# Alternating row halves in two banks, a rounded row of maxima, an earlier weight piece, and two handovers in a two-block transformer kernel

**Trace summary.** The page is one execution under the profiler, slowest core; times in us unless marked ns, Lnnn a source line. Parts: engine busy times, 40 slices in busy tenths (PEclk is TensorE's granted clock), DMA queues, the critical chain, the costliest instruction groups (busy, mean ns, idle before and its releaser), DMA issues.

```text
span 656.0 us, 10871 instructions; the slowest of 8 cores (649.4 to 656.0 us)
## 1 busy us (share of the span) xinstructions
PE 577.0 (88%) x4206; PEld 473.9 (72%) x4206; DVE 424.8 (65%) x795; ACT 322.6 (49%) x584; POOL 39.4 (6%) x53
## 2 busy tenths in 40 slices
PE   3999999999987889999999999899799781967774
PEld 2999999998876689999999888688687440222221
DVE  3888677896576589988888744585633259543342
ACT  5876431775586567656556633465244421211112
POOL 1000000000000000000000000000000004333220
PEclk9999999999989989999999999989799975555555
DMA  8956647244543177988765597459569957999995
GB/s 247 293 167 201 222 149 208 66 129 130 191 129 128 42 202 236 304 285 280 278 200 176 186 306 244 156 176 281 187 193 295 330 178 220 333 346 330 343 329 157
DMA packets 36559, 145.26 MB, mean 221 GB/s; under 512 B 4120, under 2 KB 5528, under 8 KB 32284
## 3 DMA queue, kind: packets, MB, share of 16 engines
q1 hardware_dynamic: 29072, 105.40, 50.6%
q0 software_dynamic: 4752, 33.56, 15.4%
q10 hardware_dynamic: 2684, 5.61, 2.9%
HBM read 144.41 MB, written 1.19 MB: 222 GB/s over the span
## 4 chain that ended last, share of the span: by engine, by line
PE 74%; DMA 11%; DVE 8%; ACT 3%; issue 3%; DVEq 0%; ACTq 0%; POOLq 0%
PE ring L698 13%; PE ring L701 12%; PE ring L702 12%; DMA sb_experts<-experts,sb_area 10%; PE acc L698 6%; PE acc L702 5%; PE acc L701 5%; PE acc L893 4%; PE ring L1080 2%; PE ring L1446 1%; PE acc L1426 1%; PE ring L1019 1%; PE ring L733 1%; PE acc L746 1%; DMA sb_area<-x 1%
## 5 line engine op out<-in xcount | busy, mean ns | idle before, releaser
L1511 ACT ACTIVATE sb_halves<-sb_raw 128x1024 fp32r<-128x1024 f32 x132 | 137.1, 1058 | 106.4 <-PE ring L698 59.6
L2033 DVE TENSOR_TENSOR sb_halves<-sb_raw,sb_halves 128x1024 fp32r<-128x1024 f32 x132 | 157.4, 1223 | 44.4 <-ACT sb_halves L1511 42.5
L698 PE MATMUL ring<-sb_XH,sb_halves 128*128 128x256 f32 x544 | 155.4, 286 | 0.3 <-DVE sb_halves L2033 0.2
L701 PE MATMUL ring<-sb_XL,sb_halves 128*128 128x256 f32 x544 | 153.9, 283 | 0.0
L702 PE MATMUL ring<-sb_XH,sb_halves 128*128 128x256 f32 x544 | 153.9, 283 | 0.0
L698 PEld LDWEIGHTS ring<-sb_XH,sb_halves 128*128 128x128 f32 x544 | 104.3, 192 | 3.2 <-issue 2.9
L701 PEld LDWEIGHTS ring<-sb_XL,sb_halves 128*128 128x128 f32 x544 | 104.3, 192 | 0.0
L702 PEld LDWEIGHTS ring<-sb_XH,sb_halves 128*128 128x128 f32 x544 | 104.3, 192 | 0.0
L1426 PE MATMUL acc<-sb_xrows,sb_row_hot 64*128 64x512 f32 x64 | 38.6, 705 | 36.9 <-DVE sb_area L2631 33.2
L2631 DVE SCALAR_TENSOR_TENSOR sb_area<-sb_experts,acc 128x1024 f32<-128x1024 f32 x28 | 34.1, 1221 | 45.8 <-DMA sb_experts<-experts,sb_area 42.9
L1426 PEld LDWEIGHTS acc<-sb_xrows,sb_row_hot 64*128 64x128 f32 x64 | 16.1, 309 | 63.2 <-DVE sb_area L2631 43.0
(11 more groups left out here) (421 smaller groups left out, 985.0 us busy)
## 6 DMA issues: line engine op xcount, KB each, us to landing
sb_raw<-wstream SPq DMA_DIRECT2D x132, 512.0 KB, 5.2
sb_area<-wstream SPq DMA_DIRECT2D x46, 512.0 KB, 6.8
sb_whole<-wstream SPq DMA_DIRECT2D x14, 512.0 KB, 7.6
sb_area<-gains ACTq DMA_DIRECT2D x3, 512.0 KB, 6.8
sb_area<-mem SPq DMA_DIRECT2D x1, 1024.0 KB, 16.0
sb_area<-consts SPq DMA_DIRECT2D x1, 1024.0 KB, 9.7
relvec<-relrow ACTq DMA_DIRECT2D x1, 1024.0 KB
sb_keys<-keys ACTq DMA_DIRECT2D x1, 1024.0 KB, 11.7
```

The costliest lines, as they stand in the source:

```text
L698: ins = mm(out, w[0], x[0], start=first, stop=False)
L701: mm(out, w[0], x[1], start=False, stop=False)
L1511: A(hi[:, r, :], raw[:, r, :], ACT.Copy).then_inc(S("hi_ready"), 1)
L2033: tt(lo[:, r, :], raw[:, r, :], hi[:, r, :].bitcast(F32), ALU.subtract).then_inc(S("lo_ready"), 1)
```

**Timings so far.**

| what | value |
|---|---|
| median of 3 runs | 657.88 us (657.53 to 686.79) |
| the profiled execution's own time | 657.81 us |
| its span on the slowest core, core 0 | 656.0 us |
| TensorE busy | 577.0 us (88%) |
| VectorE busy | 424.8 us (65%) |
| ScalarE busy | 322.6 us (49%) |
| GpSimd busy | 39.4 us (6%) |
| mean granted TensorE clock, core 0 | 0.893 |
| 60 to 98 us: TensorE busy | 38.0 of 38 us |
| 106 to 120 us: TensorE, VectorE busy | 13.99 and 12.97 of 14 us |
| 492 to 516 us: TensorE busy; DMA | 23.31 of 24 us; 308 GB/s |
| 557 to 656 us: TensorE busy; DMA | 69.22 of 99 us; 307 GB/s |

**Reference program.**

```python
def hgrn2_chunkwise(q, k, log_f, v):            # first block, 4 heads of 64
    ...
        rel = jnp.exp(jnp.where(causal, g[:, :, :, None, :] - g[:, :, None, :, :], NEG_BIG))
        attn = jnp.einsum('bhtk,bhtsk,bhsk->bhts', qc, rel, kc)
def mlstm_chunkwise(q, k, v, i_pre, f_pre):     # first block, 4 heads
    ...
        m_t = jnp.maximum(a, jnp.max(dlog, axis=-1))
        w = jnp.exp(dlog - m_t[..., None]) * jnp.einsum('bhtd,bhsd->bhts', qc, kc)
def hybrid_mixer(...):                          # second block
    ...
    g = jax.nn.sigmoid(merge_logit.astype(jnp.float32)).reshape(B_, S_, N_BRANCH, D_MODEL).astype(h.dtype)
    # the two branches, each times its gate, are summed and multiplied by w_out
def peer_ffn(h, wq, subkeys, u, v):             # second block
    ...
    s1, i1 = lax.top_k(s[:, :, 0], PEER_TOPK)
    s2, i2 = lax.top_k(s[:, :, 1], PEER_TOPK)
    ...
    top_s, pos = lax.top_k(cand, PEER_TOPK)
```

**Modification.** Six edits. Each level, and `hOff`, writes its two heads into two banks in turn instead of one after the other (`hOff` becomes two jobs of the ring, and its fence is gone). The row of maxima is stored in the rounded type, with its rounding error in partitions 32 to 35, and is broadcast with a selector of 36 partitions. In the second block one weight piece is split before the query rows are copied (ScalarE) and before the gates are (VectorE). The two branches are added in PSUM by products with the identity, each as soon as it is gated. The first search of a score list reads the list in its PSUM bank; ScalarE's copy of it is gone.

```diff
@@ -279,7 +279,8 @@
         slot(k)
         level(k - 3)
     slot(11)
-    job(("hOff",), "hg_off")
+    for odd in range(2):
+        job(("hOff", odd), "hg_off")
     job(("mgT",), "mgT_copied")
     job(("mD", 0), "ml_arg")
     job(("mQK", 0), "ml_w")
@@ -487,7 +488,10 @@
         gates_w = split("gates_w", pl, 288)
         oc = hgD
         relv = gain[:, 0:512]
-        sel4 = pl.take(512).rearrange("p (h t) -> p h t", h=4)
+        sel4 = sb("sel4", AREA_AT + pl.at, 512, F32R).rearrange("p (h t) -> p h t", h=4)
+        pl.take(512)
+        mrow = sb("mrow", AREA_AT + pl.at, T, F32R)
+        pl.take(T)
         cqT = t1[:, 0:4]
 
         pl = Place(stage)
@@ -679,14 +683,6 @@
             def done(ins, name):
                 ins.then_inc(bank_ready[JOB[name] % NB], 1)
 
-            fences = [0]
-
-            def fence(ins):
-
-                fences[0] += 1
-                ins.then_inc(S("pe_fence"), 1)
-                pe.wait_ge(S("pe_fence"), fences[0])
-
             def piece(key, k):
 
                 q = 2 * SLOT_AT[key] + k
@@ -1065,20 +1061,21 @@
                 B = 2 ** lv
                 late = slice(B // 2, B) if lv else slice(0, 1)
                 n = P // B * (late.stop - late.start)
-                for odd in range(2):
-                    r = slice(odd * HD, odd * HD + HD)
-                    b = bank(("hG", lv, odd))
-                    for t in range(NT):
-                        for c in range(2):
-                            at = c * T + t * P
+                banks = [bank(("hG", lv, odd)) for odd in range(2)]
+                for t in range(NT):
+                    for c in range(2):
+                        at, k = c * T + t * P, 2 * t + c
+
+                        for odd in range(2):
+                            r = slice(odd * HD, odd * HD + HD)
                             if lv == 0:
                                 ks, qs = hk[r, at:at + P], TT["hq"][r, c, t * P:(t + 1) * P]
                             else:
                                 ks = hgX[r, lv % 2, at:at + P]
                                 qs = ks.rearrange("p (m b) -> p m b", b=B)[:, :, late]
-                            k = 2 * t + c
-                            ins = mm(b[:, k * n:(k + 1) * n], ks, qs, start=True, stop=True)
-                    done(ins, ("hG", lv, odd))
+                            ins = mm(banks[odd][:, k * n:(k + 1) * n], ks, qs, start=True, stop=True)
+                            if k == 3:
+                                done(ins, ("hG", lv, odd))
 
             ML = [(0, [0, 1], slice(0, T)), (0, [2, 3], slice(0, T)), (1, [0, 1, 2, 3], slice(P, T))]
 
@@ -1088,7 +1085,7 @@
                 n = tok.stop - tok.start
                 b = bank(("mD", u))
                 for i, h in enumerate(heads):
-                    ins = mm(b[:, i * n:(i + 1) * n], sel4[:, h, :], gi[:, 6, tok], start=True, stop=True)
+                    ins = mm(b[:, i * n:(i + 1) * n], sel4[0:36, h, :], mrow[0:36, tok], start=True, stop=True)
                 done(ins, ("mD", u))
                 b = bank(("mQK", u))
                 for i in EVEN_ODD[len(heads)]:
@@ -1113,15 +1110,14 @@
             input_slot(11)
 
             pe.wait_ge(S("hg_x"), LV + 1)
-            b = bank(("hOff",))
-            for h in EVEN_ODD[4]:
-                if h == 1:
-                    fence(ins)
+            banks = [bank(("hOff", odd)) for odd in range(2)]
+            for h in range(4):
                 r = slice((h % 2) * HD, (h % 2) * HD + HD)
                 at = (h // 2) * T
-                ins = mm(b[:, h * P:(h + 1) * P], hgX[r, LV % 2, at:at + P], hgX[r, LV % 2, at + P:at + T],
-                         start=True, stop=True)
-            done(ins, ("hOff",))
+                ins = mm(banks[h % 2][:, (h // 2) * P:(h // 2 + 1) * P], hgX[r, LV % 2, at:at + P],
+                         hgX[r, LV % 2, at + P:at + T], start=True, stop=True)
+                if h >= 2:
+                    done(ins, ("hOff", h % 2))
 
             pe.wait_ge(S("ml_rows"), 1)
             b = bank(("mgT",))
@@ -1149,7 +1145,7 @@
                     if t:
                         ins = mm(o, WT[:, 2, h * P:(h + 1) * P], v1[:, 1, h, :], start=False, stop=True)
                 done(ins, ("mO", t))
-            pe.wait_ge(S("hg_off"), 1)
+            pe.wait_ge(S("hg_off"), 2)
             for t in range(NT):
                 b = bank(("hO", t))
                 for h in range(4):
@@ -1358,8 +1354,14 @@
             attended_T(1, on)
             branch(1)
 
-            pe.wait_ge(S("merged"), 1)
-            quarters_T(("mT",), mg[:, 0, :])
+
+            b = bank(("mT",))
+            for br in range(2):
+                pe.wait_ge(S("merged"), br + 1)
+                for h in range(2):
+                    ins = mm(b[:, h * P:(h + 1) * P], mg[:, br, h * P:(h + 1) * P], ident, start=br == 0 and h == 0,
+                             stop=br == 1 and h == 1)
+            done(ins, ("mT",))
             pe.wait_ge(S("mT_ready"), 1)
             pe.wait_ge(S("merge_sigmoid"), 2)
             for c in range(KC):
@@ -1404,7 +1406,7 @@
                 done(ins, ("ps", h))
 
             pe.wait_ge(S("u_ready"), 1)
-            pe.wait_ge(S("merged"), 1)
+            pe.wait_ge(S("merged"), 2)
             query(0, 0, 2)
             done(squares_sum(bank(("ssum",)), 1), ("ssum",))
             query(0, 2, KC)
@@ -1785,6 +1787,7 @@
                     ins = A(dst[:, t, :], b[:, t, :], ACT.Copy, scale=rstd_x[:, t:t + 1])
                 link(ins, "bank_taken_act")
 
+            pieces(1)
             b = got(act, ("fqT",))[:, 0:4 * TO].rearrange("p (g c t) -> p g c t", g=NG, c=2)
             act.wait_ge(S("key_zero"), 2)
             for c in range(2):
@@ -1792,7 +1795,7 @@
                     r, m = slice(e * HD, (e + 1) * HD), slice((2 * c + e) * TO, (2 * c + e + 1) * TO)
                     ins = A(qpad.rearrange("p (g c) m -> p g c m", g=NG)[r, :, c, m], b[r, :, c, :], ACT.Copy)
             link(ins, "bank_taken_act")
-            pieces(2)
+            pieces(1)
             exponents(FOX)
             scaled_rows(("fv", 0), fv[:, :, 0:256])
             through(act, ("cw1", 1), 1)
@@ -1858,8 +1861,6 @@
                 link(A(pqr[:, h, :], acc[:, h, 1 - h, 0:QC], ACT.Copy, scale=rstd_u), "pq_rows")
                 b = got(act, ("pqT", h))[:, 0:2 * P].rearrange("p (k m) -> p k m", k=2)
                 link(A(qlist[:, 2 * h:2 * h + 2, :], b, ACT.Copy), "pq_turned")
-                b = got(act, ("ps", h))[:, 0:2 * NKEY].rearrange("p (k n) -> p k n", k=2)
-                link(A(ps[:, 2 * h:2 * h + 2, :], b, ACT.Copy), "ps_copied")
                 if h == 0:
                     for n in range(2):
                         b = got(act, ("xeR", n))[0:TO]
@@ -1889,8 +1890,8 @@
             G = nc.gpsimd
             link = stepper(pool, "pool_step")
 
-            link(G.memset(sel4, 0.0), "row_zero")
-            link(G.memset(gi[:, 6, :], 0.0), "row_zero")
+            link(G.memset(sel4.bitcast(F32), 0.0), "row_zero")
+            link(G.memset(mrow.bitcast(F32), 0.0), "row_zero")
             for z in (mkz, akz):
                 ze = z.rearrange("p (c e) t -> p c e t", e=2)
                 link(G.memset(ze[HD:P, :, 0, :], 0.0), "pad_zero")
@@ -2174,7 +2175,9 @@
             feed(("T1", 0))
             link(tt(lbw[:, 0:2], C("lb", 0, 2), C("lb", 0, 2), ALU.subtract))
             dve.wait_ge(S("row_zero"), 2)
-            link(V.tensor_copy(sel4[0:4], ident[0:4, 0:4].unsqueeze(2).to_broadcast([4, 4, P])))
+            for r in (slice(0, 4), slice(32, 36)):
+                ins = V.tensor_copy(sel4[r], ident[r, r].unsqueeze(2).to_broadcast([4, 4, P]))
+            link(ins)
             normed(memr, rms)
 
             row = [gi[0:4, k, :] for k in range(8)]
@@ -2211,7 +2214,9 @@
             link(tt(row[2], row[0], row[4], ALU.subtract))
             link(V.memset(row[7], 0.0))
             link(V.tensor_tensor_scan(row[5], row[7], row[2], 0.0, ALU.max, ALU.max))
-            link(ts(row[6], row[5], -1.0, None, ALU.mult))
+
+            link(ts(mrow[0:4], row[5], -1.0, None, ALU.mult))
+            link(stt(out=mrow[32:36], in0=row[5], scalar=-1.0, in1=mrow[0:4].bitcast(F32), op0=ALU.mult, op1=ALU.subtract))
             link(tt(row[7], row[4], row[5], ALU.add), "ml_rows")
 
             def exponents(lv):
@@ -2289,7 +2294,9 @@
                     row_copy(n - 10)
 
             row_copy(2)
-            link(V.tensor_copy(hgA[:, 2], got(dve, ("hOff",)).rearrange("p (h t) -> p h t", h=4)), "hg_off")
+            for odd in range(2):
+                b = got(dve, ("hOff", odd))[:, 0:2 * P].rearrange("p (h t) -> p h t", h=2)
+                link(V.tensor_copy(hgA[:, 2, odd::2], b), "hg_off")
             link(V.tensor_copy(rc.rearrange("p q t h -> p (q t h)"), got(dve, ("mgT",))[:, 0:16]), "mgT_copied")
             ML = [(0, [0, 1], T), (0, [2, 3], T), (1, [0, 1, 2, 3], P)]
 
@@ -2492,7 +2500,6 @@
```

(21 more changed lines are left out.)

**Predicted.** TensorE was taken to set the pace where most of the change acts. Savings of 5 + 0.6 + 1.5 + 2.2 + 0.4 + 0.3 = 10 us, less 1.5 us, gave 649.5 us, range 645 to 656.

**Outcome.** The changed kernel takes 647.83 us (median of 4 runs, 647.32 to 648.96), the kernel before 657.70 us beside it. The profiled execution took 647.75 us, its span on the slowest core, now core 1, is 645.9 us. TensorE is busy for 568.9 us instead of 577.0. In the first four experiments the chip held the clock of most cores down, also for the kernel before (687.23 us), so their whole times are not compared and they are read stage by stage on the cores that kept their clock.

A forecast was written before the change was run, and what follows sets the result against it.

The forecast's parts named there:

- 1.5 taken off: Whole kernel: 1.5 us deducted for VectorE, busy around the maxima stage, and for weight transfers late in the second block.
- the levels: Eight levels, 60 to 120 us: alternating row halves between two banks overlaps products, 0.6 us each, about 5 us.
- the rounded maxima: Maxima stage: broadcasting the maxima in one rounded pass saves 1 to 2 us.
- the early piece: Second block, near 467 us: weight piece split first; query rotation 1.2 us later, TensorE resumes about 2.2 us earlier.
- The off-diagonal products: Products right after the levels: alternating halves between two banks saves 0.6 us.
- The two handovers at the end: Removed branch sum saves 0.4 us; removed score-list copy saves 0.3 us, after slower PSUM reads take back half.
- The late weight transfers: Late in the second block: weight transfers near 300 GB/s, part of the 1.5 us deducted from the gain.

The follow-up runs named there:

- the first four experiments: Changed kernel with weight piece put back (682.09 us) or level order put back (675.90 us); kernel before with idle products (690.00 us) or early weight piece alone (677.75 us).

**Why the prediction was right, and which of its terms were not.**

**The main cause of the gain** is the weight piece that is split earlier in the second block. With this edit alone the kernel before took 651.92 us against 657.15 us, 5.2 us (3.6 to 6.8) beside a whole gain of 8.7. Its stage, from the query rows' turn to the rotation of the keys, fell from 13.4 us (12.5 to 13.7 over the cores) to 9.0 on every core, which is about half of what all stages gave together.

**The forecast of 649.5 us, faster by 1 to 2%,** held: 647.83 us. The sum was 10 us with 1.5 taken off; 8.7 were measured. But the largest terms behind it were mis-sized: the levels and the rounded maxima were counted about 3.6 us too high together, the early piece 2.2 us too low, and 1.5 us were taken off for all. That these made up for each other is luck.

**The early piece, forecast at 2.2 us, gave 4.4 in its stage.** The forecast was that TensorE would resume 2.2 us earlier when the weight piece that VectorE splits just before is split first. The wait itself was judged well: TensorE stood 3.83 us before and 0.97 + 0.18 = 1.15 us after, 2.7 us less. What the forecast left out is what the wait did to the products behind it. Before, the granted clock fell in the wait and was 0.51, the 1.2 GHz level, over the next 5.2 us, where 24 passes started 0.21 us apart. After, the clock stayed at 1.00 (2.4 GHz) and they start 0.12 us apart. With twelve unused products put into the wait of the kernel before, which released nothing earlier, its stage fell from 13.4 to 11.5 us. So of the 4.4 us, 2.7 are the wait, and the 1.7 that are left fit the 1.9 us that keeping the clock gave alone. The slow passes stood in the chain of the kernel before, right behind the wait, and could have been priced. The Trainium skill, "TensorE: Matmul & The Clock Gate", section "Why this matters for your kernels", advises against gaps between bursts of products because the clock drops in them; this trace agrees, with 0.77 in the wait and 0.51 behind it.

**The levels, forecast at 0.6 us each, 5 in all, gave 2.6.** The mechanism was right: the passes of the two row halves, in two banks, start 7 ns apart in pairs. A level, the 16 passes (eight float32 products) of one step of the gated recurrence, fell from 1.53 to 1.04 us, and with the old order put back it took 1.53 us again and its stage 2.6 us more. The size per level was off since the old order had part of the overlap already: the last four passes of the first half ran beside the first four of the second, so the steps of 112 ns fell from twelve to eight and not from sixteen. Eight times 0.49 would be 3.9 us; the rest was lost to VectorE. On core 0 the first two levels and the weight slots between them took 15.23 us from start to start before and 15.21 after, though both levels were shorter, since TensorE then stood 0.92 us for a weight residual:

```profile
50.32 0.36 PE L694 MATMUL ring<-sb_XH,sb_halves 128*128 128x256 f32 x1 [0.92 <-DVE sb_halves L2034]
```

VectorE is busy for 12.5 of the 14 us from 36 to 50 us. Another 0.29 us is lost ahead of the last level. What sets the 112 ns between two passes of one half, their weight loads or the passes themselves, was not separated. The Trainium skill, "PSUM — Partial Sum Buffer", section "PSUM bank collisions raise a hardware error", says that different row tiles can't write one bank at the same time; no run here shows that, as each variant with the halves side by side had two banks.

**The off-diagonal products, which join the two token tiles, were forecast at 0.6 us and gave 0.8,** 1.41 us before and 0.65 after to the start of the next line. But it came from the fence that two banks make needless, and not from alternating; with the heads in their old order they took 0.65 us too.

**The rounded maxima, forecast at 1 to 2 us, gave 0.2 to 0.3.** This step failed. The forecast was that the broadcast of the running maxima in one pass instead of two would shorten the path by what it saves TensorE. It saves TensorE about 1.4 us, but VectorE sets the pace there: on core 1 the chain after runs through it from 100.45 to 111.40 us. With float32 products put back in the changed kernel the stage took 19.0 us instead of 18.8 and the kernel 648.70 us, ratio 0.9865 (0.9842 to 0.9889) against 0.9868. On core 0 the saving became a loss: behind TensorE's new wait of 0.76 us the granted clock was 0.58 over the next 4 us, and the stage took 20.3 us. The forecast knew that VectorE was busy there (12.97 of 14 us from 106 us on) and took 1.5 us off the whole for it, while it counted the term itself in full.

**The two handovers at the end, forecast at 0.4 and 0.3 us, gave 0.2 and 0.4,** read from their stages, as neither was run alone. VectorE's sum of the two branches (0.44 us) is gone, but four passes wait for the second branch now where two transposes of 0.45 us did, so from the end of its gate to the copy of the turned rows it is 0.88 us instead of 1.06. For the search of the score list the forecast let slower reads from PSUM take back half. Reads from PSUM took nothing back: two searches of 128 values cost 0.50 us from the bank and 0.49 from SBUF. The Trainium skill, "Perfetto Trace Analysis", section "Optimizing Scalar/DVE Operations", gives VectorE about 60 ns of access overhead on SBUF and 125 on PSUM; for these searches the trace shows no such difference, and the measurement decides.

**The late weight transfers took nothing.** From the rotation to the last turned branch every kernel needed 35.3 us on the cores with full clock, before as after.

**What to carry to other kernels.**

Price a TensorE wait with the products behind it: look at their spacing and the granted clock of the next microseconds, as the wait of 3.8 us here cost 1.7 to 1.9 us more. When an engine stands on a piece of work that another could have done earlier, look in that engine's own program order for an instruction it waits on first; moving one weight piece gave more here than shortening eight groups of products. A saving on TensorE next to a VectorE that is 90% busy is to be counted from the chain as it will be after, not from the one before, and it can turn into a wait that lowers TensorE's clock. Before pricing two groups of products that are to overlap, look at the starts of single passes for what overlaps already.

**What the runs showed of the hardware that was not expected.**

- Twelve useless products in a wait of 3.8 us shortened the stage by 1.9 us, because the granted clock stayed at 1.00 instead of 0.77 in the wait and 0.51 behind it.
- A wait of 0.97 us and one of 0.18 us right after it left the clock at 1.00 on all eight cores of the changed kernel. A wait of 0.76 us, at 109 to 112 us in the same kernel, was followed by a clock of 0.58 over the next 4 us on one core of eight.
- Two row halves in turn brought 16 passes of 64 columns from 1.53 to 1.04 us. In the old order, all of one half and then all of the other, the second half, by the spacing of the starts, began 6 ns behind the fifth pass of the first; eight passes of 128 columns took 0.65 us to the next line in either order.
- A search of eight maxima costs the same from PSUM as from SBUF, 0.50 and 0.49 us for two of 128 values.
